# A shorter candidate list in the product-key routing, and an earlier place for the exponentials, the picks and the first one-hots

### What is the reference?

```python
s = jnp.einsum('nhpd,hpkd->nhpk', q, sub_keys)
s_top, i_top = lax.top_k(s, 16)                       # 16 of 128, for both sides
cand = (s_top[:, :, 0, :, None] + s_top[:, :, 1, None, :]).reshape(N, 8, 256)
cand_idx = (i_top[:, :, 0, :, None] * 128 + i_top[:, :, 1, None, :]).reshape(N, 8, 256)
best, pos = lax.top_k(cand, 16)
experts = jnp.take_along_axis(cand_idx, pos, axis=-1)
gates = jax.nn.softmax(best, axis=-1)
h = jax.nn.gelu(jnp.einsum('tpkd,td->tpk', u[experts], x))
y = jnp.einsum('tpk,tpkd->td', gates * h, v[experts])
```

### What was edited?

The second top-16 of `route` runs over 78 of the 256 pairs, in three blocks: the first 2 of one side with all 16 of the other, the next 3 with the first 8, the last 11 with the first 2. A pair outside them is beaten by 16 others or more. Six added operations on 128 positions turn a position in the short list into one in the list of 256. The exponentials come after slab 56; the picks are transposed after slab 60; and the first one-hots and their gated copies are made among the last four splits of u's first half.

```diff
-EXP_AT = 60
+EXP_AT = 56
+PICKS_AT = 60
+CAND_BLOCKS = ((0, 2, 16, 0), (2, 5, 8, 32), (5, 16, 2, 56))
+NCAND = 78
...
-                cand = CAND.rearrange("p (h a b) -> p h a b", h=PH, a=TOPK)
-                nc.vector.tensor_tensor(cand, v[:, :, 0, :].unsqueeze(3).broadcast_to([P, PH, TOPK, TOPK]),
-                                        v[:, :, 1, :].unsqueeze(2).broadcast_to([P, PH, TOPK, TOPK]),
-                                        ALU.add).then_inc(s_rt, 1)
-                spend(2200)
-                dve.wait_ge(s_rt, TT * l + tt + 1)
                 ch = CAND.rearrange("p (h c) -> p h c", h=PH)
-                eh = EQ.rearrange("p (h c) -> p h c", h=PH)
+                eh = EQ[:, 0:PH * NCAND].rearrange("p (h c) -> p h c", h=PH)
+                for a0, a1, nb, at in CAND_BLOCKS:
+                    na = a1 - a0
+                    ins = nc.vector.tensor_tensor(
+                        ch[:, :, at:at + na * nb].rearrange("p h (a b) -> p h a b", b=nb),
+                        v[:, :, 0, a0:a1].unsqueeze(3).broadcast_to([P, PH, na, nb]),
+                        v[:, :, 1, 0:nb].unsqueeze(2).broadcast_to([P, PH, na, nb]), ALU.add)
+                    ins.then_inc(s_rt, 1)
+                spend(1100)
+                dve.wait_ge(s_rt, 3 * (TT * l + tt + 1))
                 for b in range(2):
-                    top16(lambda c: ch[:, c, :], lambda c: eh[:, c, :], BEST, POS, range(4 * b, 4 * b + 4), 340, spend)
+                    top16(lambda c: ch[:, c, :], lambda c: eh[:, c, :], BEST, POS, range(4 * b, 4 * b + 4), 230, spend)
                 join()
+                pos = POS.rearrange("p h k -> p (h k)").bitcast(U32)
+                mark(nc.vector.tensor_scalar(PAB[:, 0, :].bitcast(U32), pos, 120, None, ALU.bitwise_and))
+                mark(nc.vector.tensor_scalar(PAB[:, 1, :].bitcast(U32), pos, 126, None, ALU.bitwise_and))
+                join()
+                rows = ROUT[tt][:, 0:2, :]
+                mark(nc.vector.tensor_scalar(rows[:, 0, :], PAB[:, 0, :].bitcast(U32), 32.0, 48.0, ALU.max, ALU.min))
+                mark(nc.vector.tensor_scalar(rows[:, 1, :], PAB[:, 1, :].bitcast(U32), 7.0, 384.0, ALU.mult, ALU.max))
+                join()
+                link(nc.vector.tensor_tensor(rows[:, 0, :], rows[:, 0, :], rows[:, 1, :], ALU.add))
+                link(nc.vector.scalar_tensor_tensor(out=pos, in0=rows[:, 0, :], scalar=-416.0, in1=pos,
+                                                    op0=ALU.add, op1=ALU.add))
+                spend(1500)
...
-                while fed[0] <= L["u"] + HALF:
+                while fed[0] < L["u"] + PICKS_AT + 2:
                     feed()
...
+                one_hots(0, 0, 0, g0)
+                feed()
+                gated(0, 0, 2 * GB * l)
+                while fed[0] <= L["u"] + HALF:
+                    feed()
                 for half in range(2):
...
                     if half == 1:
                         split_w(0, NCH * l + 1, 0)
-                    one_hots(0, 0, half, at)
-                    gated(0, 0, eq)
+                        one_hots(0, 0, half, at)
+                        gated(0, 0, eq)
...
-                u_steps(SCORES_AT, HALF)
+                u_steps(SCORES_AT, PICKS_AT)
                 pe.wait_ge(s_route, TT * (l + 1))
                 for w in range(3):
...
+                u_steps(PICKS_AT, HALF)
                 u_steps(HALF, NCH, with_g=True)
```

More of the change, by code:

```diff
@@ L270, in build @@
         SK = B(O_SK, 2048)
-        CAND = B(O_CAND, 2048)
+        CAND = B(O_CAND, PH * NCAND)
         EQ = B(O_EQ, 2048)
@@ L1165, in route @@
                                         ALU.subtract).then_inc(s_ge, 1)
-                spend(700)
+                spend(900)
                 pab = PAB.bitcast(U32).rearrange("p s (h k) -> p s k h", h=PH)
@@ L1742, in _ @@
                 u_steps(0, SCORES_AT)
-                pe.wait_ge(s_rt, TT * l + 1)
+                pe.wait_ge(s_rt, 3 * (TT * l + 1))
                 key_scores(L, 1)
-                u_steps(SCORES_AT, HALF)
+                u_steps(SCORES_AT, PICKS_AT)
                 pe.wait_ge(s_route, TT * (l + 1))
```

### What does the profiler show before the change?

How to read it: one execution, slowest core, us unless ns; L and a number is a source line. 1 busy time by engine, 2 the same in 40 slices (tenths; PEclk the granted TensorE clock), 3 DMA queues, 4 the chain that set the end, 5 groups by cost and what they waited for, 6 DMA issues and landing times.

```text
span 4004.4 us, 80146 instructions
## 1 busy us (share of the span) xinstructions
PE 3905.8 (98%) x27696; PEld 3497.3 (87%) x27696; DVE 2965.1 (74%) x5316; ACT 1799.3 (45%) x2575; POOL 206.1 (5%) x214
## 2 busy tenths in 40 slices
PE   9999999999999999999998999999999999999999
PEld 7899998888789999788776999988888799998887
DVE  5689778865569877885558797788656689778865
ACT  5444434444444433444443444344445444434444
POOL 2000000000410000000133000000001000000000
PEclk9999999999999999999999999999999999999999
DMA  5355445555435544555541554445555355545555
GB/s 190 106 174 173 164 166 168 173 188 189 143 121 165 176 164 166 171 172 192 188 136 45 173 178 162 165 167 174 186 192 179 103 174 173 167 165 169 173 188 172
DMA packets 182350, 659.57 MB, mean 165 GB/s; under 512 B 20039, under 2 KB 20039, under 8 KB 181728
## 3 DMA queue, kind: packets, MB, share of 16 engines
q1 hardware_dynamic: 181600, 653.87, 49.1%
q0 software_dynamic: 640, 4.29, 0.3%
HBM read 657.03 MB, written 1.05 MB: 164 GB/s over the span
## 4 chain that ended last, share of the span: by engine, by line
PE 91%; DVE 5%; issue 2%; ACT 1%; DMA 0%; POOL 0%; DVEq 0%; SPq 0%; ACTq 0%
PE ps L1370 29%; PE ps L1372 28%; PE ps L1371 28%; PE ps L1701 3%; DVE lo L762 1%; PE ps L1690 1%; DVE big L1080 1%; DVE big L920 1%; PE ps L1432 0%; DVE resid L789 0%; DVE big L1069 0%; PE ps L1551 0%; PE ps L1643 0%; DVE big L1173 0%; PE ps L1487 0%
## 5 line engine op out<-in xcount | busy, mean ns | idle before, releaser
L762 DVE TENSOR_TENSOR lo<-raw,hi 128x1024 fp32r<-128x1024 f32 x1227 | 1503.5, 1226 | 861.4 <-PE ps L1372 848.6
L504 ACT CAST hi<-raw 128x1024 fp32r<-128x1024 f32 x1243 | 1274.3, 1051 | 905.0 <-PE ps L1372 810.7
L1370 PE MATMUL ps<-xhi,hi 128*128 128x256 f32 x4632 | 1327.3, 287 | 12.3 <-DVE lo L762 7.1
L1371 PE MATMUL ps<-xlo,hi 128*128 128x256 f32 x4632 | 1311.9, 283 | 0.0
L1372 PE MATMUL ps<-xhi,lo 128*128 128x256 f32 x4632 | 1311.6, 283 | 0.0
L1370 PE MATMUL ps<-hi,xhi 128*128 128x512 f32 x2656 | 1055.7, 397 | 8.3 <-DVE xlo L1204 6.2
L1372 PE MATMUL ps<-hi,xlo 128*128 128x512 f32 x2656 | 1037.4, 391 | 0.0
L1371 PE MATMUL ps<-lo,xhi 128*128 128x512 f32 x2656 | 1036.1, 390 | 0.0
L1370 PEld LDWEIGHTS ps<-xhi,hi 128*128 128x128 f32 x4632 | 890.2, 192 | 17.7 <-DVE lo L762 10.8
L1371 PEld LDWEIGHTS ps<-xlo,hi 128*128 128x128 f32 x4632 | 890.4, 192 | 0.0
L1372 PEld LDWEIGHTS ps<-xhi,lo 128*128 128x128 f32 x4632 | 889.8, 192 | 0.0
(11 more groups left out here) (220 smaller groups left out, 2154.3 us busy)
## 6 DMA issues: line engine op xcount, KB each, us to landing
raw<-in_stream SPq DMA_DIRECT2D x1243, 512.0 KB, 3.3
big<-in_sk POOLq DMA_DIRECT2D x4, 1024.0 KB, 7.3
resid<-in_x SPq DMA_DIRECT2D x2, 512.0 KB, 3.8
out<-resid SPq DMA_DIRECT2D x1, 1024.0 KB, 4.0
prm<-in_prm POOLq DMA_DIRECT2D x1, 59.0 KB, 4.7
big<-in_wup POOLq DMA_DIRECT2D x1, 34.0 KB, 3.7
```

The costliest lines, as they stand in the source:

```text
L504: nc.scalar.copy(hi[:, base % HI, :], raw[:, k, :]).then_inc(s_hi, 1)
L762: nc.vector.tensor_tensor(lo[:, base % LO, :], raw[:, base % RAW, :], hi[:, base % HI, :], ALU.subtract).then_inc(s_lo, 1)
L1370: nc.tensor.matmul(out_, lh, rh, start=start, stop=False)
L1371: nc.tensor.matmul(out_, lh, rl, start=False, stop=False)
```

### How fast was the old version?

| | |
|---|---|
| time, median of 3 runs (lowest to highest) | 4005.32 us (4004.14 to 4006.36) |
| the profiled execution: its own time, its span | 4006.54 us, 4004.4 us |
| TensorE busy | 3905.8 us, 98% |
| VectorE busy | 2965.1 us, 74% |
| ScalarE busy | 1799.3 us, 45% |
| chain of waits, TensorE's share | 91% |
| mean granted TensorE clock | 0.994 |
| picks' transposes in the trace, first and last start | 421.7 us, 3425.1 us |

### What was expected?

The prediction took TensorE to bound this stretch. Removing most of its 2.07 us idle at the picks in every layer gives about 8.3 us, with nothing for shorter lists themselves: 3997 us, between 3992.5 and 4001.5 us.

### What happened to the run time?

About level: a run takes 0.43% less time than it did.

| | before | after |
|---|---|---|
| time, median of 6 runs each (lowest to highest) | 4005.62 us (4004.14 to 4006.64) | 3988.56 us (3987.06 to 3990.37) |
| span of the profiled execution | 4004.4 us | 3985.8 us |
| VectorE busy | 2965.1 us | 2909.1 us |
| TensorE busy | 3905.8 us | 3894.5 us |
| chain of waits: TensorE's share, VectorE's share | 91%, 5% | 93%, 3% |

The ratio is 0.9957, with a 95% interval of 0.9945 to 0.9969: 17.1 us faster, where about 8.3 us were forecast.

What follows compares the result with a forecast made beforehand.

Steps and rivals of the forecast that it cites:

- the stall of TensorE where it waits for VectorE's one-hots of the picks: Layer 0, 421 to 430 us: 2.07 us TensorE idle; most of it goes in every layer, about 8.3 us.
- VectorE's shorter lists bring nothing by themselves, since TensorE sets the pace there: In u's first half TensorE is busy throughout, so less VectorE work in the route gains no time by itself.
- The size of the stall: TensorE's idle time at the picks' transposes and first one-hots, taken as 2.07 us in layer 0.
- make the earlier schedule possible: Shorter lists end the route about 11 us, nearly four slabs, earlier, matching the exponentials' move four slabs forward.
- The estimate of 14 us saved on the searches: VectorE's route: searches over 78 instead of 256 values, about 230 instead of 412 ns, 80 operations a layer.
- some 3 us given back: VectorE's route: the three smaller sums and six position operations offset some 3 us of the searches' saving.
- The fit after the picks: After slab 60 TensorE has 5.7 us of slabs; VectorE's passes, one-hots and one split take 5.4 us: just fits.
- The loss at the exponentials: Layer 0, 410 to 421 us: 0.81 us TensorE idle stays, as ScalarE still changes its function table twice.

### Why was the prediction wrong?

The kernel became 17.1 us faster, not 8.3 us. The main cause is the one forecast, the stall of TensorE where it waits for VectorE's one-hots of the picks: 9.6 us of the 17.6 us that the traces show in the routing stages. With the picks' transposes four slabs earlier VectorE has time to make the first one-hots while TensorE still has slabs to work on. Two further gains were left out of the sum, and the stall itself was mis-sized. Slabs are counted here from 0 in each layer's u, and a slab's loss is what stands above the 2.88 us from its first matmul to that of the next (2.84 us in the prediction, whose count of 169 matmuls takes in those cut by the window's edges).

**The step that failed: "VectorE's shorter lists bring nothing by themselves, since TensorE sets the pace there".** TensorE sets the average pace, but its losses did not sit only at the end, as the prediction had it: TensorE also lost time at three single slabs of each routing stage (13, 27 and 56), because VectorE's split for the next slab (its remainder `lo`) came late: 0.60, 0.25 and 0.42 us, 1.27 us a layer, 5.1 us in all. With the short list alone, everything else at its old place, the three losses were gone and the kernel took 3999.98 against 4006.37 us; its trace gives 1.26 us a layer, and the rest of that difference lies elsewhere. On top of the moves the list is worth 0.86 us a layer, since there the loss at 56 falls together with that of the exponentials. The prediction judged from a window of 20 us without such a slab. The profile before had the sign, in TensorE's waits over the whole span (who waited for whom, total us, times, longest):

```profile
PE ps L1370 <- DVE lo L762: 8.8, 19, 1.1
```

For slab 13 the mechanism is shown: a sum of 2.28 us stood unbroken between two splits, TensorE had only the two buffers of `lo` in reserve, and with that sum cut in two, its amount unchanged, the loss went (slabs 0 to 55 took 165.17 instead of 165.78 us). For slab 27 the trace of before has the same picture with other operations, 4.33 us between the starts of two splits (VectorE's timeline, layer 0; start us, us; a split, three sums, a last sum, the next comparison, the late split):

```profile
310.80 1.23 DVE L762 TENSOR_TENSOR lo<-raw,hi 128x1024 fp32r<-128x1024 f32 x1 [0.52 <-PE ps L1372]
311.94 1.47 DVE L1184 TENSOR_TENSOR big<-big 128x1024 f16<-128x1024 f16 x3
313.45 0.38 DVE L1187 TENSOR_TENSOR big<-big 128x128 f32<-128x128 f16 x1
313.87 1.23 DVE L1173 TENSOR_TENSOR big<-big,iap 128x2048 f16<-128x2048 f16 x1
315.13 1.23 DVE L762 TENSOR_TENSOR lo<-raw,hi 128x1024 fp32r<-128x1024 f32 x1
```

Ahead of slab 57 the same operations make 4.34 us. With the short list alone the two gaps are 2.96 and 2.88 us, and at the first of them a split stands among the operations of L1184. The list changes both VectorE's work and the estimates by which splits are placed; no run parted the two for slabs 27 and 56.

**The size of the stall.** The prediction took 2.07 us of idle time per layer from a window's busy column. The starts of the matmuls give 2.46 us at slab 64, of which 0.07 us, the first matmul behind the transposes, only moved to slab 60, so 2.39 us, 9.6 us in four layers instead of 8.3 us. A matmul's record lasts 0.28 us while the next starts after 0.12 us, so every pause shows some 0.16 us too short in busy time; here there were two, which is 0.3 of the 0.4 us. The Trainium skill warns (Perfetto Trace Analysis, "Identifying the Most-Contended Engine") that matmul busy time is no good measure of how close TensorE is to its limit, as matmuls are pipelined. The trace agrees, with 2.07 us by busy time against 2.46 us by the starts.

**What was not in the sum: the clock.** In layers 1 and 2 of the kernel before, TensorE ran the slab behind the stall at a granted clock of 0.50, 15 matmuls in 3 us instead of 24, which cost 1.5 us in each, 3.0 us together. TensorE had just waited 1.65 us for the one-hots and 0.42 us for a split. In the profiled executions of three kernels that kept the stall (the kernel before, the one with the short list alone, the one with only the pairs' sum cut in two) the clock fell at that slab in 5 of 12 layers; in three that had it removed (the kernel after, the one with the moves alone, the one with the one-hots behind the last split) in none of 12. So where the stall went, the half clock behind it went too; that rests on one profiled execution of each kernel. The prediction read layer 0 alone, where the clock stayed full. The Trainium skill (TensorE: Matmul & The Clock Gate, "What's actually happening") names two states of TensorE's clock, 1.2 GHz when idle and 2.4 GHz when busy. The traces agree: every recorded stretch has a granted clock of 0.50 or 1.00, with 0.21 us between the starts of two matmuls at one level and 0.12 us at the other.

Together 9.6, 5.1 and 3.0 us are 17.7 us, against 17.6 us that the traces show in the routing stages. The other 1.0 us between the two profiled spans lies in the mixers and at the start, where other stretches fell to half clock; no run here ties it to the change.

**A reason that was wrong, though the sum did not rest on it: that the shorter lists "make the earlier schedule possible".** With all 256 pairs and only the moves, the kernel took 3991.92 us: the gates were done 1.2 us before TensorE came to the picks. The estimate of 14 us saved on the searches was good (VectorE's groups give 31.1 us before and 16.4 us after, in layer 0), but that time was not what the schedule lacked. The other half of that reckoning was off: the sums and the position operations together were put at some 3 us given back. The six position operations alone cost 3.0 us a layer, but the three smaller sums took 2.2 us where the large one had taken 4.6 us, so 0.6 us were given back. In layer 0 the last result of VectorE's routing, ahead of the gates, came 159.2 us after the first matmul of u, instead of 174.3 us: 15.0 us earlier, not 11 us.

**What held.** The fit after the picks was tight, as computed (5.4 of 5.7 us): the split of slab 62 was ready 0.19 us before TensorE needed it. VectorE after the picks, from the kernel after (timeline; copies, one-hots, split, gated copies):

```profile
411.18 0.68 DVE L1342 TENSOR_SCALAR gatep<-ps 128x512 f16<-128x512 f32 x1
411.90 0.69 DVE L1343 CAST e2p<-ps 128x512 f16<-128x512 f32 x1
412.51 0.68 DVE L1344 CAST e1p<-ps 128x512 f16<-128x512 f32 x1
413.11 0.68 DVE L1345 SCALAR_TENSOR_TENSOR gatep<-ps,gatep 128x512 f16<-128x512 f32 x1
413.82 0.42 DVE L1240 TENSOR_TENSOR ohg<-iota,e2p 128x512 f16<-128x512 f16 x1
414.16 0.68 DVE L1242 TENSOR_TENSOR oh<-iota,e1p 128x1024 f16<-128x1024 f16 x1
414.76 1.22 DVE L767 TENSOR_TENSOR lo<-raw,hi 128x1024 fp32r<-128x1024 f32 x1
415.90 0.42 DVE L1249 TENSOR_TENSOR ohg<-ohg,gatep 128x512 f16<-128x512 f16 x1
```

The loss at the exponentials stayed: 1.06 us a layer before, 1.07 us after, four slabs earlier. With the one-hots put behind the last split again, the copies and three splits come first and the kernel took 3987.57 us, so the tight order was not needed; that it fitted decided nothing.

### What carries over to other kernels?

Where TensorE sets the pace and another engine feeds it through two buffers, look at each step's time and not at the stage's average: a long operation between two feeds costs time although the feeding engine is fast enough on the whole, and cutting it in two can be enough. When a result must cross two engines and come back, place its start by the slabs of work that the waiting engine still has, and read the idle time from the starts of the matmuls. Look at the granted clock in every layer: here a stall of 2.4 us could cost 1.5 us more behind it, and only in some of the layers.

### What was not expected of the hardware?

A wait of TensorE as short as 1.65 us and then 0.42 us was followed by a slab at half clock, 1.5 us lost on 2.88 us, in some layers and not in others with the same wait to 0.1 us. Which layers it is changes from kernel to kernel: 1 and 2 before, 0 and 3 with the short list alone, 2 with the pairs' sum cut in two. What decides it was not tried.
